# Weight pieces of four K tiles in place of two in a two-layer encoder trunk

## What was changed

A piece is now the whole group of four K tiles: one 1 MB load in place of two of 512 KB, one ScalarE and one VectorE instruction of 128 x 2048 in place of two of 128 x 1024, and one wait of TensorE and one completion count for a group in place of two. The raw ring has two slots of 1 MB in place of four of 512 KB, so its size in SBUF is the same, as is that of the high and low parts.

```diff
-HALVES = 2 * NG
-RAW = 4
+RAW = 2
...
-        raw = sb("raw", [P, RAW, 2, SW])
-        w_hi = sb("w_hi", [P, HALVES, 2, SW], F32R)
-        w_lo = sb("w_lo", [P, HALVES, 2, SW], F32R)
+        raw = sb("raw", [P, RAW, 4, SW])
+        w_hi = sb("w_hi", [P, NG, 4, SW], F32R)
+        w_lo = sb("w_lo", [P, NG, 4, SW], F32R)
...
-                for n in range(HALVES):
-                    if not (first and n < RAW):
-
-                        sp.wait_ge(lo_ready, s * HALVES + n - RAW + 1)
-                    sp.dma_start(raw[:, n % RAW], source(n // 2, n % 2)).then_inc(raw_landed[n % RAW], 16)
+                for g in range(NG):
+                    if not (first and g < RAW):
+
+                        sp.wait_ge(lo_ready, s * NG + g - RAW + 1)
+                    sp.dma_start(raw[:, g % RAW], source(g)).then_inc(raw_landed[g % RAW], 16)
...
-                for n in (2 * g, 2 * g + 1):
-                    act.wait_ge(raw_landed[n % RAW], 16 * (2 * s + n // RAW + 1))
-                    if not first:
-
-                        act.wait_ge(pe_done, (s - 1) * HALVES + n + 1)
-                    nc.scalar.activation(w_hi[:, n], raw[:, n % RAW], ACT.Copy).then_inc(hi_ready, 1)
+                act.wait_ge(raw_landed[g % RAW], 16 * (2 * s + g // RAW + 1))
+                if not first:
+
+                    act.wait_ge(pe_done, (s - 1) * NG + g + 1)
+                nc.scalar.activation(w_hi[:, g], raw[:, g % RAW], ACT.Copy).then_inc(hi_ready, 1)
...
-                for n in (2 * g, 2 * g + 1):
-                    dve.wait_ge(hi_ready, s * HALVES + n + 1)
-                    nc.vector.tensor_tensor(w_lo[:, n], raw[:, n % RAW], w_hi[:, n].bitcast(F32), ALU.subtract).then_inc(lo_ready, 1)
+                dve.wait_ge(hi_ready, s * NG + g + 1)
+                nc.vector.tensor_tensor(w_lo[:, g], raw[:, g % RAW], w_hi[:, g].bitcast(F32), ALU.subtract).then_inc(lo_ready, 1)
...
-                for hf in range(2):
-                    n = 2 * g + hf
-                    pe.wait_ge(lo_ready, s * HALVES + n + 1)
-                    for kk in range(2):
...
-                    last.then_inc(pe_done, 1)
+                pe.wait_ge(lo_ready, s * NG + g + 1)
+                for kk in range(4):
...
+                last.then_inc(pe_done, 1)
```

More of the change, by code:

```diff
@@ L313, in in_rows @@
             def in_rows(view, col):
-                return lambda g, hf: view[:, 4 * g + 2 * hf:4 * g + 2 * hf + 2, bass.ds(col, SW)]
+                return lambda g: view[:, 4 * g:4 * g + 4, bass.ds(col, SW)]
             def out_rows(view, j):
-                return lambda g, hf: view[:, bass.ds(4 * j + 2 * hf, 2), SW * g:SW * (g + 1)]
+                return lambda g: view[:, bass.ds(4 * j, 4), SW * g:SW * (g + 1)]
             def load_mlp(layer):
@@ L332, in _ @@
             sp.dma_start(pool_keep, pool_consts).then_inc(pool_landed, 16)
-            load_strip(S_POOL, lambda g, hf: pool_view[0, g][:, 2 * hf:2 * hf + 2, :], first=True)
+            load_strip(S_POOL, lambda g: pool_view[0, g], first=True)
             load_mlp(0)
@@ L416, in u_relu @@
             def u_relu(j, layer, s, banks):
-                act.wait_ge(pe_done, s * HALVES + HALVES)
+                act.wait_ge(pe_done, s * NG + NG)
                 for tb in range(TB):
@@ L542, in _ @@
                     if t == 0 and g == 0:
-                        act.wait_ge(pe_done, S_Q * HALVES)
+                        act.wait_ge(pe_done, S_Q * NG)
                         act.dma_start(lam_in[:].rearrange("p a b -> p (a b)"),
@@ L631, in h_add @@
             def h_add(s, g):
-                dve.wait_ge(pe_done, s * HALVES + 2 * g + 2)
+                dve.wait_ge(pe_done, s * NG + g + 1)
                 cols = slice(g * SW, (g + 1) * SW)
@@ L721, in _ @@
                     pooled_parts(g + 2)
-                dve.wait_ge(pe_done, 2 * g + 2)
+                dve.wait_ge(pe_done, g + 1)
                 if g:
@@ L754, in v_out @@
             def v_out(j):
-                dve.wait_ge(pe_done, (j * 2 + S_KV + 2) * HALVES)
+                dve.wait_ge(pe_done, (j * 2 + S_KV + 2) * NG)
                 for tb in range(TB):
@@ L895, in group @@
             def group(s, g, tiles, banks, start, stop):
-                for hf in range(2):
-                    n = 2 * g + hf
-                    pe.wait_ge(lo_ready, s * HALVES + n + 1)
-                    for kk in range(2):
[L901 to L908, removed]
-                    last.then_inc(pe_done, 1)
+                pe.wait_ge(lo_ready, s * NG + g + 1)
+                for kk in range(4):
+                    hi, lo = tiles[kk]
+                    begin = start and kk == 0
+                    end = stop and kk == 3
+                    for tb in range(TB):
+                        tok = slice(tb * P, (tb + 1) * P)
+                        nc.tensor.matmul(banks[tb][:], hi[:, tok], w_hi[:, g, kk, :], start=begin, stop=False)
+                        nc.tensor.matmul(banks[tb][:], hi[:, tok], w_lo[:, g, kk, :], start=False, stop=False)
+                        last = nc.tensor.matmul(banks[tb][:], lo[:, tok], w_hi[:, g, kk, :], start=False, stop=end)
+                last.then_inc(pe_done, 1)
             def in_group(s, g, tile, banks):
```

## The computation

```python
def sqrelu_mlp(h, w_in, w_out):
    u = jax.nn.relu(h @ w_in)
    return (u * u) @ w_out

def reference(...):
    for l in range(DEPTH):                       # DEPTH = 2
        if l < N_A_LAYERS:
            h = h + multiscale_pool_mixer(rms_norm(h, mix_norm[l]), pool_w[l], pool_scale[l])
        else:
            h = h + diff_attention(rms_norm(h, mix_norm[l]), k, v, w_q[j], lam[j], subln[j], w_o[j], cos, sin, l)
        h = h + sqrelu_mlp(rms_norm(h, mlp_norm[l]), w_mlp_in[l], w_mlp_out[l])
        if l == N_A_LAYERS - 1:
            k, v = shared_kv(h, kv_norm, w_kv, cos, sin)
    return rms_norm(h, final_norm)
```

## Where the time went without the edit

| what | before |
|---|---|
| time, median of 3 runs | 1888.04 us (1887.61 to 1889.03) |
| span of the profiled execution | 1886.5 us |
| TensorE matmul busy | 1851.7 us (98%) |
| VectorE busy | 1151.0 us (61%) |
| ScalarE busy | 840.5 us (45%) |
| TensorE clock granted, mean | 0.996 of full speed |
| raw weights' DMA queue, share of 16 engines' span | 57.2% |

### Its profile

The page is one execution under the profiler, slowest core; times in us unless marked ns, Lnnn a source line. Parts: engine busy times, 40 slices in busy tenths (PEclk is TensorE's granted clock), DMA queues, the critical chain, the costliest instruction groups (busy, mean ns, idle before and its releaser), DMA issues.

```text
span 1886.5 us, 24435 instructions
## 1 busy us (share of the span) xinstructions
PE 1851.7 (98%) x8425; PEld 1539.2 (82%) x8425; DVE 1151.0 (61%) x1417; ACT 840.5 (45%) x1061; POOL 10.5 (1%) x14
## 2 busy tenths in 40 slices
PE   6999999999999999999999999999999999999997
PEld 5788888888888888888888888888888888888886
DVE  6755556665656565755556777565655565556665
ACT  5544444444444444744435545444444444444442
POOL 0000000000000000000000000000000000000000
PEclk9999999999999999999999999999999999999999
DMA  7555555556565655556654446556566555555552
GB/s 263 184 191 184 189 188 178 191 190 197 180 198 181 194 185 192 161 191 196 195 192 149 139 153 212 181 182 193 185 194 193 191 189 187 189 189 178 184 194 89
DMA packets 178009, 348.69 MB, mean 185 GB/s; under 512 B 10594, under 2 KB 10676, under 8 KB 177332
## 3 DMA queue, kind: packets, MB, share of 16 engines
q1 hardware_dynamic: 177408, 346.33, 57.2%
q10 hardware_dynamic: 564, 1.88, 0.3%
HBM read 346.07 MB, written 2.10 MB: 185 GB/s over the span
## 4 chain that ended last, share of the span: by engine, by line
PE 57%; issue 38%; DVE 3%; ACT 1%; DMA 1%; POOL 0%; SPq 0%; POOLq 0%; DVEq 0%
PE bank L908 18%; PE bank L906 18%; PE bank L907 18%; PE bank L924 2%; DVE w_lo L588 1%; DMA raw<-in_pool_w 1%; DVE h L636 0%; DVE a_lo L614 0%; PE bank L1045 0%; ACT w_hi L379 0%; DVE h L730 0%; DVE scratch L727 0%; DVE scratch L702 0%; DVE b_lo L608 0%; PE bank L1061 0%
## 5 line engine op out<-in xcount | busy, mean ns | idle before, releaser
L379 ACT ACTIVATE w_hi<-raw 128x1024 fp32r<-128x1024 f32 x648 | 677.5, 1061 | 809.7 <-PE bank L908 806.6
L588 DVE TENSOR_TENSOR w_lo<-raw,w_hi 128x1024 fp32r<-128x1024 f32 x648 | 774.2, 1220 | 317.0 <-ACT w_hi L379 312.7
L906 PE MATMUL bank<-w_hi,a_hi 128*128 128x512 f32 x1344 | 528.3, 393 | 0.0
L908 PE MATMUL bank<-w_hi,a_lo 128*128 128x512 f32 x1344 | 524.0, 390 | 0.0
L907 PE MATMUL bank<-w_lo,a_hi 128*128 128x512 f32 x1344 | 523.7, 390 | 0.0
L906 PE MATMUL bank<-w_hi,b_hi 128*128 128x512 f32 x1248 | 488.4, 391 | 0.7 <-issue 0.7
L908 PE MATMUL bank<-w_hi,b_lo 128*128 128x512 f32 x1248 | 485.9, 389 | 0.0
L907 PE MATMUL bank<-w_lo,b_hi 128*128 128x512 f32 x1248 | 485.8, 389 | 0.0
L636 DVE TENSOR_TENSOR h<-bank,h 128x512 f32<-128x512 f32 x288 | 185.5, 686 | 230.4 <-PE bank L908 230.4
L908 PEld LDWEIGHTS bank<-w_hi,a_lo 128*128 128x128 f32 x1344 | 252.6, 188 | 52.8
L907 PEld LDWEIGHTS bank<-w_lo,a_hi 128*128 128x128 f32 x1344 | 252.9, 188 | 51.1
(11 more groups left out here) (81 smaller groups left out, 349.9 us busy)
## 6 DMA issues: line engine op xcount, KB each, us to landing
raw<-in_w_mlp_in SPq DMA_DIRECT2D x256, 512.0 KB, 3.8
raw<-in_w_mlp_out SPq DMA_DIRECT2D x256, 512.0 KB, 4.9
raw<-in_w_kv SPq DMA_DIRECT2D x64, 512.0 KB, 4.1
raw<-in_w_q SPq DMA_DIRECT2D x32, 512.0 KB, 4.9
raw<-in_w_o SPq DMA_DIRECT2D x32, 512.0 KB, 4.2
raw<-in_pool_w SPq DMA_DIRECT2D x8, 512.0 KB, 9.1
h<-in_x SPq DMA_DIRECT2D x2, 1024.0 KB, 6.3
out<-scratch SPq DMA_DIRECT2D x3, 512.0 KB, 4.7
```

Of the source, the lines that this page charges most:

```text
L379: nc.scalar.activation(w_hi[:, n], raw[:, n % RAW], ACT.Copy).then_inc(hi_ready, 1)
L588: nc.vector.tensor_tensor(w_lo[:, n], raw[:, n % RAW], w_hi[:, n].bitcast(F32), ALU.subtract).then_inc(lo_ready, 1)
L906: nc.tensor.matmul(banks[tb][:], hi[:, tok], w_hi[:, n, kk, :], start=begin, stop=False)
L908: last = nc.tensor.matmul(banks[tb][:], lo[:, tok], w_hi[:, n, kk, :], start=False, stop=end)
```

## Expected

The prediction took TensorE, 98% busy, to bound the kernel, so the change could only alter waits. It summed 2 us at the start and 6 us at four waiting places to 8 us, giving 1896 us, range 1889.5 to 1905.

## Timing with the edit

The edit cost 0.75% of the run time.

| | before | after |
|---|---|---|
| time, median of 3 runs | 1888.04 us | 1902.13 us (1901.61 to 1902.21) |
| span of the profiled execution | 1886.5 us | 1900.2 us |
| TensorE standing still (span less busy) | 34.8 us | 43.6 us |
| VectorE busy | 1151.0 us | 1131.7 us |
| ScalarE busy | 840.5 us | 783.2 us |

The ratio of after to before is 1.0075, with a 95% interval from 1.0062 to 1.0089. The kernel became slower by 14.1 us, although ScalarE and VectorE have less to do.

The account below looks back on a forecast made before the run.

Parts of the forecast that it names:

- Direction and mechanism: Whole kernel: slower, chance 0.72, because copy and subtraction within a group no longer overlap.
- the start: Kernel start: subtractions end near 22.5 in place of 20.47, so pooled parts and first products move by 2 us.
- four places where TensorE already waited: Three norm transposes and one attention wait: no slack, so each passes on 1 to 2 us, say 6 in all.
- Nothing lost in the steady strips: Steady strips: no loss; a slot's round takes 10.7 us against TensorE's 10.9, and splits run three groups (16 us) ahead.
- Up to 2.1 us later for what stands behind a split: VectorE work behind a split: up to 2.1 us later, as 1.06 + 1.22 us becomes about 2.0 + 2.4.
- The rival forecast: Not slower: more slack behind splits, larger instructions save fixed cost, only the start's 2 us remain, 1890 us; within 0.2%: 0.24.

## Afterwards

### Why the prediction was right, and where it was off

The forecast was 1896 us, slower by 8, in a range from 1889.5 to 1905; 1902.13 was measured, slower by 14.1. Direction and mechanism held. The sum was 2 us for the start and 6 for four places where TensorE already waited. By the two traces both terms were too small (4.2 us, and 9.1 for the keys and the attention), and most of the second was put in the wrong places. The four places that the forecast listed waited only 1.4 us longer than before (3.7 in place of 3.5 us, and 2.9 in place of 1.7), so that the time still fell within the range is in part luck.

The main cause of the measured outcome is that one copy and one subtraction of a whole group, in series, stand ahead of the small work of the attention on ScalarE and VectorE. Shown: with the splits of a whole group but the old 512 KB loads, the kernel took 1902.43 us, as long as with the whole change; with the 1 MB loads but the old half splits it took 1889.32 us, against 1887.21 us for the kernel before beside them. The kernel before, with the one change that both half copies of a group start only when TensorE is done with the whole group, took 1889.43 us, so the late start is the smaller part. With the whole change, but the row maxima taken ahead of the split, it took 1892.35 us, so about 10 us go by the order of work in the attention alone. That move also removes a wait of 1.7 us which the kernel before had; the change's own loss there is 7.2 us by the two traces.

- **Nothing lost in the steady strips: right.** TensorE was busy for all 710 us from 60 to 770 us in both traces, and its lateness stood at 4.24 us throughout. With the 1 MB loads alone ScalarE waited for weights of the MLPs in 148 places, 397 us in all (250.5 + 146.2), and TensorE never did: a lead of three groups covers it.
- **Two us at the start: right in mechanism, half in size by these traces.** The first matmul behind the pooled parts came 2.03 us later, as forecast. But the lateness had grown to 4.2 us by 105 us. From 20 to 40 us the mean granted clock was 0.83 after and 0.91 before, that is, more of it at the lower of TensorE's two levels. How much of this second half belongs to the change is not shown: with whole-group splits and the old loads the clock from 20 to 40 us was 0.83 too, but from 55 to 75 us it was 1.00 in place of the 0.91 after the change, and the lateness at the same matmul was only 2.1 us.
- **Four places with waits, 1 to 2 us each: the wrong term.** The forecast took the rows of TensorE's waits for the list of places without slack: three at the transposes of the residual stream, one in the attention. The transposes wait 3.7 us in place of 3.5. From the MLP to the keys about 2 us were lost, 0.9 of them in a wait of the keys' own matmuls that was not on the list. The attention lost 7.2 us: 1.85, 2.28 and 1.47 at three places, as much for each as forecast, and 1.58 behind the last. Two of the three were not on the list, since TensorE did not wait there; in one the attention output was used 0.15 us after it was done, about the same distance as where TensorE waits, so its slack was nil.
- **Up to 2.1 us later for what stands behind a split: about right.** Scores, maxima, exponentials and output of one pair of heads pass three subtractions and two copies in series, 10.5 us of a chain of 25.6 us, but the delays hardly add up: the first row bias comes 1.6 us later than before, counted from the scores, the second 2.4 and the attention output 2.3.
- **What a wait sets off was left out.** The third attention wait (2.9 us) was followed by matmuls at the lower clock, which added 1.6 us. In the whole trace TensorE stood still for 8.8 us more, and its busy time for the same 8425 matmuls grew by 4.9 us.

The rival forecast, 1890 us with only the start's loss left, would have needed more slack behind the splits; moving the maxima gave the attention that slack, and the kernel came to 1892.35 us.

The Trainium skill, page "Perfetto Trace Analysis", section "Optimizing Scalar/DVE Operations", says that grouping into larger operations can improve throughput if the engine is saturated. This case agrees with the condition: the larger pieces saved VectorE 774.2 - 742.7 = 31.5 us and ScalarE 677.5 - 620.8 = 56.7 us, but these were busy for 61% and 45% of the span, and the kernel became slower.

### What to carry to other kernels

Before making pieces larger, look at what stands behind them in the same engine's program and lies on a latency chain; work that is needed only much later belongs behind such small work. A missing wait is no slack: compare when a result is done with when it is used, at each place where the chain returns, and compare that distance with the one where the engine does wait. Larger instructions lower the busy time of an engine, which brings nothing where that engine isn't the limit.

### What the runs showed of the hardware

Once TensorE had waited 2.9 us in the attention, its next matmuls ran slower, in the timeline of TensorE after the change (start, duration, instruction, [idle before]):

```profile
1107.52 1.00 PE L1056 MATMUL bank<-keep,probs 128*128 128x128 f32 x6 [2.92 <-DVE scratch L871]
...
1109.17 0.63 PE L903 MATMUL bank<-w_hi,a_lo 128*128 128x512 f32 x1
1109.60 0.63 PE L901 MATMUL bank<-w_hi,a_hi 128*128 128x512 f32 x1
...
1111.62 0.39 PE L903 MATMUL bank<-w_hi,a_lo 128*128 128x512 f32 x1
1111.85 0.39 PE L901 MATMUL bank<-w_hi,a_hi 128*128 128x512 f32 x1
```

They start 0.43 us apart, and 0.23 us once the rate is back. The granted clock was 0.51 of full speed from 1108 to 1111 us and 1.00 from 1112 to 1115. Over this stretch the lateness grew from 12.01 to 13.59 us, so 1.6 us more were lost behind a wait of 2.9 us. Behind the wait of 2.03 us at 1075.48 the matmuls were back at 0.23 us at once. With whole-group splits and the old 512 KB loads there were two such slow stretches in the attention, one of them behind a wait of the same 2.03 us, so the length of the wait alone does not tell. With the row maxima ahead of the split there was none.

The Trainium skill, page "TensorE: Matmul & The Clock Gate", section "Wait — 56ns, not 53.3ns?", gives 426.7 ns from start to start for a matmul of 512 columns at 1.2 GHz and 215.7 ns at 2.4 GHz. The trace agrees at the lower level (0.43 us); at the higher one it shows 227 ns here, 12 matmuls in 2.72 us.
